# Weights, high parts and drains reordered where the up product gives way to the down product

### What is the reference?

```python
D_MODEL = 1024; SEQ = 1024; DEC_BATCH = 8; DEC_SEQ = 4; D_FF = 4 * D_MODEL   # 1056 tokens in all
def merge_and_ffn(x, y_ssm, y_attn, g_ssm, g_attn, w_ssm_out, w_attn_out, w_o, norm2_g, w_up, w_down):
    mix = jax.nn.sigmoid(g_ssm) * (y_ssm @ w_ssm_out) + jax.nn.sigmoid(g_attn) * (y_attn @ w_attn_out)
    x = x + mix @ w_o
    h = rms_norm(x, norm2_g)
    return x + jnp.square(jax.nn.relu(h @ w_up)) @ w_down
```

### What does the change do?

The first buffer of down weights changes place with two accumulators and the output staging, and its first load waits for an earlier product of the last up chunk. ScalarE's rounding of a down operand pair is split in two functions; the relu operand of product n + 1 is rounded before the weight operand of product n. VectorE's sums of the last up chunk move behind the drains of the first down products, and two of its low parts move; GpSimd's first sums move ahead of its second low part; the stores of the last sums move behind two loads.

```diff
-    raw_d = [view(o, 4, D) for o in (23320, 40792)]
+    raw_d = [view(o, 4, D) for o in (10648, 40792)]
-    CA = {X: view(10648, 4, TF), Y: view(12760, 4, TF), W: view(2200, 4, TF), Z: view(4312, 4, TF)}
+    CA = {X: view(23320, 4, TF), Y: view(25432, 4, TF), W: view(2200, 4, TF), Z: view(4312, 4, TF)}
-    yout = view(23320, 8, EH)
+    yout = view(10648, 8, EH)
...
                 if c == LASTC:
                     load_raw_b(2)
-                    sp.wait_ge(up_mm, at_u(c, 6) + 1)
+                    sp.wait_ge(up_mm, at_u(c, 1) + 1)
                     load_raw_d(0)
...
-            for j, buf in ((T1, T1s), (T2, T2s), (T3, T3s), (T4, T4s)):
-                sp.wait_ge(ts_done, 4 * LASTC + (T1, T2, T3, T4).index(j) + 1)
-                store_h(LASTC, j, buf)
             for n in range(5, ND):
                 sp.wait_ge(db_lo, n - 2)
                 load_raw_b(n)
+                if n == 6:
+                    for j, buf in ((T1, T1s), (T2, T2s), (T3, T3s), (T4, T4s)):
+                        sp.wait_ge(ts_done, 4 * LASTC + (T1, T2, T3, T4).index(j) + 1)
+                        store_h(LASTC, j, buf)
...
-            def high_d(n):
-                d, p = DJ[n]
-                i, j, _ = PROD[p]
+            def high_db(n):
                 if n < SLOTS:
                     act.wait_ge(up_mm, at_u(LASTC, (7, 5, 2, 4, 3)[n]) + 1)
                 else:
                     act.wait_ge(dn_mm, 4 * (n - SLOTS + 1))
                 act.wait_ge(raw_b_in[n % 3], 16 * (n // 3 + 1))
                 nc.scalar.activation(dbh[n % SLOTS], raw_b[n % 3], ACT.Copy).then_inc(db_hi, 1)
+
+            def high_da(n):
+                d, p = DJ[n]
+                i = PROD[p][0]
                 if i >= S1:
                     act.wait_ge(sd_done, 4 * d + (1, 2, 3, 4)[i - S1])
                 elif i != A22:
...
                 if p == 5:
+                    if c == LASTC:
+                        high_db(0)
+                        high_da(0)
                     square_22(c)
                 if p == 2:
                     square_11(n)
                     if c == LASTC:
-                        high_d(0)
-                        high_d(1)
+                        high_db(1)
+                        high_da(1)
...
+            high_db(2)
             for n in range(2, ND):
-                high_d(n)
+                if n + 1 < ND:
+                    high_db(n + 1)
+                high_da(n)
...
                 if which == 1:
+                    if d == 0:
+                        low_done(pool, U_END - 1)
                     for j in (2, 3):
...
                 low_d(7 * d)
-                low_d(7 * d + 1)
+                if d:
+                    low_d(7 * d + 1)
                 sums_d(d, 1)
+                if d == 0:
+                    low_d(1)
                 low_d(7 * d + 2)
...
+                    else:
+                        low_d(0)
                 if p == 2 and c == LASTC:
-                    low_d(0)
                     low_d(1)
...
-            sums_h(LASTC)
-            low_d(2)
             for n in range(ND):
+                if n == 3:
+                    for j in (T1, T2, T3, T4):
+                        dve.wait_ge(h_st[j], 16 * NCH)
                 for mt in range(4):
                     drain(n, mt)
+                    if n == 0 and mt == 0:
+                        low_d(2)
+                    if n == 1 and mt == 3:
+                        first_sums_h(LASTC)
+                    if n == 2 and mt == 0:
+                        last_sums_h(LASTC)
                     if mt == 1 and n + 3 < ND:
                         low_d(n + 3)
```

More of the change, by code:

```diff
@@ L3416, in sums_h, with first_sums_h @@
             def sums_h(c):
+                first_sums_h(c)
+                last_sums_h(c)
+            def first_sums_h(c):
                 dve.wait_ge(h12, c + 1)
@@ L3429, in sums_h, with last_sums_h @@
                 v.tensor_tensor(T2s, C22s, T1s, ALU.subtract).then_inc(ts_done, 1)
+            def last_sums_h(c):
                 v.tensor_tensor(T3s, C22s, C12s, ALU.subtract).then_inc(ts_done, 1)
```

### Where does the old version spend its time?

How to read it: one execution, slowest core, us unless ns; L and a number is a source line. 1 busy time by engine, 2 the same in 40 slices (tenths; PEclk the granted TensorE clock), 3 DMA queues, 4 the chain that set the end, 5 groups by cost and what they waited for, 6 DMA issues and landing times.

```text
span 1755.0 us, 31434 instructions
## 1 busy us (share of the span) xinstructions
PE 1646.0 (94%) x12368; PEld 1510.6 (86%) x12368; DVE 1149.8 (66%) x1946; ACT 738.5 (42%) x1333; POOL 641.3 (37%) x382
## 2 busy tenths in 40 slices
PE   6999879999999998997899999899999999999998
PEld 6997559999999955554699999899999899999998
DVE  5684666998875528872343169565555578998786
ACT  6423547547334435453322335444444433333342
POOL 6121116312212000001544330444444476777792
PEclk9999989999999989999899999999999989999999
DMA  6322151224961114006552433564444464453422
GB/s 164 107 80 59 41 67 53 94 90 119 155 170 40 42 53 146 1 1 201 187 163 90 135 90 107 178 190 166 141 141 145 168 234 160 164 168 135 136 88 99
DMA packets 170197, 209.11 MB, mean 119 GB/s; under 512 B 27410, under 2 KB 114418, under 8 KB 170002
## 3 DMA queue, kind: packets, MB, share of 16 engines
q1 hardware_dynamic: 170050, 207.10, 39.3%
HBM read 148.28 MB, written 58.78 MB: 118 GB/s over the span
## 4 chain that ended last, share of the span: by engine, by line
PE 30%; POOL 9%; DVE 4%; DMA 3%; issue 2%; ACT 2%; SPq 1%; DVEq 0%; ACTq 0%; POOLq 0%
PE psum L139 10%; PE psum L141 10%; PE psum L140 10%; POOL da_lo L3262 5%; DMA view_at<-hid_dram 3%; POOL view_at L3271 1%; ACT da_hi L3138 1%; POOL view_at L3278 1%; POOL view_at L3281 1%; POOL view_at L3274 1%; DVE view_at L3342 1%; SPq L2724 1%; DVE b_lo L3348 1%; PE psum L2863 0%; ACT db_hi L3133 0%
## 5 line engine op out<-in xcount | busy, mean ns | idle before, releaser
L139 PE MATMUL psum<-db_hi,da_hi 128*128 128x264 f32 x896 | 256.6, 286 | 13.9 <-DVE view_at L3458 8.1
L139 PE MATMUL psum<-b_hi,ua_hi 128*128 128x264 f32 x896 | 257.0, 287 | 9.9 <-DVE psum L3406 3.4
L140 PE MATMUL psum<-db_lo,da_hi 128*128 128x264 f32 x896 | 256.4, 286 | 0.0
L141 PE MATMUL psum<-db_hi,da_lo 128*128 128x264 f32 x896 | 256.4, 286 | 0.0
L141 PE MATMUL psum<-b_hi,ua_lo 128*128 128x264 f32 x896 | 256.0, 286 | 0.0
L140 PE MATMUL psum<-b_lo,ua_hi 128*128 128x264 f32 x896 | 255.4, 285 | 0.0
L3258 POOL TENSOR_TENSOR ua_lo<-view_at,ua_hi 128x512 fp32r<-128x512 f32 x99 | 137.3, 1391 | 189.2 <-ACT ua_hi L3067 189.1
L211 POOL TENSOR_TENSOR w_lo<-view_at,w_hi 128x2048 fp32r<-128x2048 f32 (+1 forms) x18 | 81.9, 4548 | 323.7 <-ACT w_hi L205 323.6
L139 PE MATMUL psum<-h_hi,w_hi 128*128 128x352 f32 x600 | 195.1, 325 | 1.3 <-POOL w_lo L211 1.3
L140 PE MATMUL psum<-h_lo,w_hi 128*128 128x352 f32 x600 | 192.7, 321 | 0.0
L141 PE MATMUL psum<-h_hi,w_lo 128*128 128x352 f32 x600 | 192.6, 321 | 0.0
(11 more groups left out here) (398 smaller groups left out, 3978.2 us busy)
## 6 DMA issues: line engine op xcount, KB each, us to landing
hid_dram<-view_at SPq DMA_DIRECT2D x112, 264.0 KB, 2.1
view_at<-hid_dram SPq DMA_DIRECT2D x56, 528.0 KB, 3.8
view_at<-w_in SPq DMA_DIRECT2D x18, 1024.0 KB, 5.4
view_at<-w_up SPq DMA_DIRECT2D x16, 1024.0 KB, 6.3
view_at<-w_down SPq DMA_DIRECT2D x32, 512.0 KB, 5.7
gate_dram<-view_at SPq DMA_DIRECT2D x48, 176.0 KB, 2.0
view_at<-gate_dram SPq DMA_DIRECT2D x16, 528.0 KB, 4.5
view_at<-cache_k SPq DMA_DIRECT2D x32, 256.0 KB, 3.5
```

The lines of the kernel that those rows point to most:

```text
L139: nc.tensor.matmul(out, lhs[0], rhs[0], start=start, stop=False, skip_group_check=more)
L140: nc.tensor.matmul(out, lhs[0], rhs[1], start=False, stop=False, skip_group_check=more)
L141: return nc.tensor.matmul(out, lhs[1], rhs[0], start=False, stop=stop, skip_group_check=more)
```

### How fast was the old version?

| what | us |
|---|---|
| median of three runs | 1759.78 (1758.2 to 1760.35) |
| the profiled execution, its own time | 1756.8 |
| its span in the trace | 1755.0 |
| TensorE busy | 1646.0 (94%) |
| VectorE busy | 1149.8 (66%) |
| ScalarE busy | 738.5 (42%) |
| GpSimd busy | 641.3 (37%) |
| first and last start of the up product's matmuls | 1053.3 and 1393.0 |
| first and last start of the down product's matmuls | 1393.6 and 1747.0 |

### What did the forecast say?

The prediction took a loop once per pair of chunks, not TensorE, to set the end. Plus 10.5 us for five longer rounds, against 3.5 us for an earlier start, made plus 7 us: 1766.5 us, range 1759 to 1773.

### Did it help?

Slower: a run takes 0.95% more time than it did.

| | us |
|---|---|
| kernel before, median of six runs | 1756.99 (1752.14 to 1760.35) |
| kernel changed, median of six runs | 1772.22 (1768.58 to 1777.85) |
| ratio changed / before | 1.0095, interval 1.0077 to 1.0114 |
| span of the profiled execution, before / changed | 1755.0 / 1769.9 |

The change makes the kernel slower by 0.95%, about 15 us.

The account below looks back on a forecast made before the run.

Parts of the forecast that it names:

- The loop sets the end: Down product: waits through GpSimd sums, weights' issue and relu operand, 42.9 us a round, set the end; TensorE needs 40.8.
- The change removes TensorE's first gap, and this head start is lost again: Switch to down product: earlier drains remove a gap of nearly 10 us of TensorE time, lost again in later stalls.
- The change is slower, because a low part moves behind the transfer: Down product loop: weight rounding waits behind the next relu operand, its low part follows; plus 7 us, slower 0.72.
- I put 2.1 us on each of five rounds: Down product loop: the new ScalarE order lengthens each of five rounds by 2.1 us, plus 10.5 us.
- I estimate 3.5 us: Start of the down product: the loop starts sooner as first low parts and sums move up, a gain of 3.5 us.
- The weights' first load hardly moves: First load of down weights: claimed to hardly move; no size given.
- The strongest way to be faster: Down product: GpSimd absorbs the displaced low part in idle time, whole TensorE gap comes back, 1751 us; faster 0.14.

### Why the time rose, and where the prediction fell short

**Main cause.** In the kernel before, a loop and not TensorE sets the pace of the down product: GpSimd's last sum of a pair of chunks frees the next weights' load, the relu operand of the next pair queues behind these weights, ScalarE rounds it and then the pair's first weight operand, GpSimd makes low parts and sums, and round again, once per pair. The change rounds the next pair's relu operand ahead of the last weight operand of the old pair. ScalarE works in order, so that weight operand waits for the transfer, and its low part on GpSimd, made during the transfer before, comes behind the landing of the relu operand, where three low parts now stand instead of two. Five rounds of the loop, from one weights' issue to the fifth after it, grew from 214.3 to 230.5 us, and the kernel from 1756.99 to 1772.22. Three runs show it: with the old ScalarE order put back in the changed kernel it took 1755.15 us (ratio to before 1.0006); with the new order alone in the kernel before 1775.97 us (1.0119); with the next pair's first relu operand ahead at that one place only 1773.82 us (1.0100).

The rule that ScalarE, VectorE and GpSimd take their instructions strictly first in, first out is stated in the Trainium skill, "PSUM — Partial Sum Buffer", section "Engine vs sequencer instructions". The trace agrees: the weight rounding whose sum was ready at 1414.78 us ran at 1426.22 us, right behind the relu operand that landed late.

**The loop sets the end.** This held. With the weights issued behind three relu operands instead of ahead of them, the loop was cut, full stretches of 42 us had 346 matmuls each, and the changed kernel took 1750.07 us.

**The change removes TensorE's first gap, and this head start is lost again.** The first half failed. In the first 40 us behind the up product the changed kernel had 239 matmuls, the kernel before 240: the single stall of 8.10 us gave way to three of 1.28, 2.59 and 2.76 us, the last two of them behind sums of the last up chunk that now stand between the first drains, and the granted clock fell to 0.64 in the third 10 us, as it had to 0.52 in the second. So the rise of the time says little on whether a head start is lost. With the old ScalarE order put back there was a small one, 251 matmuls against 240, and the time was that of before within the interval; this fits the prediction and does not prove it.

**The change is slower, because a low part moves behind the transfer.** Mechanism and direction were right; 1772.22 us lies inside the range of 1759 to 1773, but the rise of 15.2 us is over twice the 6.7 us by which the predicted time stood over the earlier median of 1759.78. Two terms of the sum were off, and one that it left at nothing. To add them up, each traced execution is counted from the start of the last matmul of the up product (the last of its three passes, 1393.3 us before, 1388.1 after). The 5.2 us between them are not put down to the change: the up product began that much earlier already, at 1048.1 against 1053.3 us, ahead of every instruction that the change moves, and it ends at 1387.2 to 1392.2 us in the traces of the other kernels. From there the span ran 1755.0 - 1393.3 = 361.7 us before and 1769.9 - 1388.1 = 381.8 after, 20.1 more:

- "I put 2.1 us on each of five rounds" was the term sized worst: the rounds grew by (230.5 - 214.3) / 5 = 3.2 us. The low part was priced near the 2.40 us that it took in the shadow of the transfer. In its new place three low parts took 8.27 us in the mean against 5.07 for two; one by one, those of the second round took 2.53, 2.88 and 3.43 us, those of before 2.53 and 2.85. That is 16.2 us in place of 10.5.
- "I estimate 3.5 us" for the loop's earlier start measured nothing: the first of the weights' issues came 1421.05 - 1393.3 = 27.7 us after the up product before and 1415.80 - 1388.1 = 27.7 us after it now. The same order was at work: GpSimd stood still 3.86 us for a weight rounding held behind a relu operand at 1397.97 us. SyncE then issued the weights at 1415.80 us, 1.0 us after GpSimd's last sum of 1414.78, because the stores of the moved sums T1 to T4 stand ahead of them. With the old ScalarE order put back, the issue came 1413.85 - 1387.3 = 26.6 us after the up product; with the new order alone in the kernel before, 1424.77 - 1392.2 = 32.6 us. So, one execution each, the moved parts did bring the start forward beside the new order, and the new order had put it back by as much.
- What follows the loop's last issue does not stand in the sum, and grew from 1755.0 - 1635.34 = 119.7 to 1769.9 - 1646.30 = 123.6 us, 3.9 more. Part of it is TensorE's clock: after the last stall by the loop the granted clock was 0.83 for 10 us, with 69 matmuls where the next 10 us had 85; before, it was 1.00, with 82, for 10 us after the last stall. The rest was not traced to one cause: the same stretch was 122.2 us with the old ScalarE order put back, so it does not follow that order alone.

That 1772.22 us lies inside the range is in part luck: the kernel before came out at 1756.99 us over six runs, 2.8 us under the 1759.78 that the prediction started from, and the same rise of 15.2 us from there would have ended above 1773.

**The weights' first load hardly moves.** This held. Its new condition is met a product sooner, but SyncE reached it only behind the stores of the chunk before, as it did before; the load began 1393.3 - 1380.85 = 12.5 us ahead of the last up matmul before and 1388.1 - 1376.30 = 11.8 us ahead of it now.

**The strongest way to be faster**, that GpSimd takes the moved low part in idle time and the first gap comes back whole, fell: GpSimd did stand still, 12.56 us at the first round, but in the wait for the landing that the low part now has to sit out as well, and the gap came back in other places.

**What stayed open.** The loss is not a sum over places. With the order undone at the last weight operand of each pair alone the kernel took 1766.93 us, since the next weight operand then stood behind the second relu operand; undone at both it took 1763.21 us, and its five rounds were still 7.6 us over before. A third such place shows in that trace, with 0.38 us of waiting; how the rest divides was not measured.

### What carries over to other kernels?

Before taking work a step ahead on an engine that runs in order, ask what the early instruction waits for: if that is a transfer, everything written behind it waits too, and what used to fill the wait no longer does. Look for the loop through all engines and the DMA queue that sets the pace, since an engine that is nearly always busy need not be it: here moving one weights' load behind three smaller loads was worth 22 us, while drains moved ahead of some work, with sums left between them, were worth nothing that could be measured. And price a piece of work where it will run, not where it ran.

### What did the runs show of the hardware?

Elementwise work of VectorE and GpSimd took longer where both ran at once. In the timeline of VectorE in the changed kernel one relu low part took 1.25 us, begun while GpSimd stood still, and another of the same shape 3.49 us beside a low part and a sum of GpSimd:

```profile
1426.54 1.25 DVE L3459 TENSOR_TENSOR db_lo<-view_at,db_hi 128x1056 fp32r<-128x1056 f32 x1
...
1432.41 3.49 DVE L3459 TENSOR_TENSOR db_lo<-view_at,db_hi 128x1056 fp32r<-128x1056 f32 x1
```

GpSimd's sums of one shape took 2.40 or about 3.4 us. The one begun at 1434.72 us, in the middle of that VectorE low part, took 3.44. The Trainium skill, "SBUF — State Buffer", section "Who interferes with whom", says that a VectorE instruction with two SBUF inputs contends with a GpSimd instruction that reads SBUF, and that the shared port pair is an exclusive lock. The trace agrees in that instructions of either engine were longer where they began beside one of the other, though no run here took one of them away.

A stall of TensorE can cost more than its own length. After one of 4.81 us in the changed kernel (idle time in brackets) the granted clock was 0.59 for 6 us, so mostly at the lower of its two levels, 1.2 GHz, and 33 matmuls ran there where the next 6 us had 52 at 1.00. The timeline of TensorE, then its windows:

```profile
1520.77 0.59 PE L139 MATMUL psum<-db_hi,da_hi 128*128 128x264 f32 x1 [4.81 <-DVE view_at L3495]
```

```profile
1522.00:1528.00 6.00, 6.00 (x33) 6.00 (x32) 5.13 (x4) 2.68 (x3) 6.00 (x3) 0.59 0.83 276
1528.00:1534.00 6.00, 6.00 (x52) 6.00 (x50) 3.91 (x5) 0.16 (x1) 5.73 (x3) 1.00 0.37 114
```

Not every stall did so: after one of 2.49 us in the kernel before, ending at 1605.78 us, the granted clock stayed at 1.00, while after one of 2.18 us in the changed kernel it was 0.83 for 10 us.
